# A depthwise convolution by token phases, a changed token selection and 20 stored weight chunks

### What does this kernel compute?

```python
def conformer_conv(u, conv_w, conv_b, conv_ln_g, conv_ln_b):
    a, g = u[..., :CONV_CHANNELS], u[..., CONV_CHANNELS:]
    h = a * jax.nn.sigmoid(g)
    h = lax.conv_general_dilated(
        h, conv_w[:, None, :].astype(h.dtype), window_strides=(1,), padding='SAME',
        dimension_numbers=('NWC', 'WIO', 'NWC'), feature_group_count=CONV_CHANNELS)
    h = h + conv_b
    h = layer_norm(h, conv_ln_g, conv_ln_b)
    return jax.nn.silu(h)

def expert_choice_moe(h, w_router, w_gate, w_up, w_down):
    B, S, D = h.shape
    capacity = CAPACITY_FACTOR * S // N_EXPERTS
    logits = jnp.einsum('bsd,de->bse', h, w_router).astype(jnp.float32)
    affinity = jax.nn.softmax(logits, axis=-1)
    gates, idx = lax.top_k(affinity.transpose(0, 2, 1), capacity)
    xg = jax.vmap(lambda hb, ib: hb[ib])(h, idx)
    a = jnp.einsum('becd,edf->becf', xg, w_gate)
    u = jnp.einsum('becd,edf->becf', xg, w_up)
    y = jnp.einsum('becf,efd->becd', jax.nn.silu(a) * u, w_down)
    y = y * gates[..., None].astype(y.dtype)
...
def reference(x, positions, ...):
    h = layer_norm(x, emb_ln_g, emb_ln_b)
...
        proj = jnp.einsum('bsd,df->bsf', h, w_in[l])
        attn_out = mla_attention(proj[..., :c1], proj[..., c1:c2], proj[..., c2:c3], positions, ...)
        conv_out = conformer_conv(proj[..., c3:], conv_w[l], conv_b[l], conv_ln_g[l], conv_ln_b[l])
        groups = jnp.concatenate([attn_out, conv_out], axis=-1)
        mix = jnp.einsum('bsf,fd->bsd', groups, w_o[l])
        h = layer_norm(DEEPNORM_ALPHA * h + mix, ln1_g[l], ln1_b[l])
        moe = expert_choice_moe(h, w_router[l], w_gate[l], w_up[l], w_down[l])
        h = layer_norm(DEEPNORM_ALPHA * h + moe, ln2_g[l], ln2_b[l])
```

### What does the change do?

The token order becomes phase order: x and the output are read and written as four phases (token 4a+f in phase f), and everything in between keeps that order. For the convolution, 4 phases x 32 channels make the 128 rows; 16 groups of channels, 9 shifts each, with matrices of 4x4 blocks of 32x32 diagonals: 144 products of 512 columns. The gated input (`hst`) is brought into that layout by 16 DMAs, and the result (`ct2`) back by 16 more. The first latent block of s2 moves into s1, ahead of the convolution; the norm of the convolution is done once over all 16 groups after it. Some weights are loaded into buffers of x and so wait for these. The selection counts straight into bf16, makes the next candidates from terms prepared ahead, moves three preparations into the loop, and sums the masks with 17 wide products, not 136 narrow ones. Chunks 28 and 46 leave `PRE`.

```diff
+NPH = 4
+TPH = S // NPH
+NG = 16
+NSH = 9
-PRE = [c for c in range(11, E * NCH) if c % 5 in (1, 3)]
-NC0, NC2, NC3 = 8, 10, 17
+PRE = [c for c in range(11, E * NCH) if c % 5 in (1, 3) and c not in (28, 46)]
+NC0, NC2, NC3 = 6, 8, 15
...
-    x_d = din("x", [S, D])
+    x_d = din("x", [S, D]).rearrange("(a f) d -> f a d", f=NPH)
...
+        def spread(b):
+            e.wait_ge(dve_hcp, 4 * b + 4)
+            for q in range(4):
+                e.dma_start(out=hph[b * 32:(b + 1) * 32, q::4, NSH // 2:NSH // 2 + TPH], in_=hst[b % 2][q * 32:(q + 1) * 32, :, :]).then_inc(ld_hph[b % 2], 16)
+
+        e.wait_ge(dve_hb, NT - 3)
         e.dma_start(out=wq_f[:], in_=wqb_d.rearrange("(k p) f -> p k f", p=128)).then_inc(ld_w, 16)
...
+        for b in range(4):
+            spread(b)
...
+        def diag(g, n=1):
+            e.tensor_tensor(out=Dg[g // 8][:, g % 8:g % 8 + n].rearrange("p g k c -> p (g k) c"), in0=eye32[:].unsqueeze(1).to_broadcast([128, n * NSH * NPH, 32]),
+                            in1=cw[:, g:g + n, :].rearrange("p g k -> p (g k)").unsqueeze(2).to_broadcast([128, n * NSH * NPH, 32]), op=ALU.mult).then_inc(dve_dg, n)
...
+    def sp_s1(e):
+        for p in range(4):
+            e.wait_ge(act_silu, NG)
+            for q in range(4):
+                e.dma_start(out=convT[q * 32:(q + 1) * 32, :, p * TPH:(p + 1) * TPH], in_=ct2[p * 32:(p + 1) * 32, q::4, 0:TPH]).then_inc(ld_conv_t, 16)
...
     def pe_s1(e):
         gate(e, end_s0)
+        e.wait_ge(pool_c, 4)
+        e.wait_ge(ld_wl, 16)
+        for c in range(4):
+            pe_latent(e, 0, c)
+        pe_sumsq_q(e, 0)
+        pe_latent(e, 0, 4)
         e.wait_ge(pool_edge, 2)
...
-                for k in range(31):
-                    i_ = e.matmul(bank(i % 2), lhsT=Dg[:, m * 31 + k, :], rhs=hcp[:, m, b * 512 + k:b * 512 + k + 512], start=(k == 0), stop=(k == 30))
...
+        for i in range(2):
+            e.wait_ge(ld_hph[i], 128)
+        for g in range(NG):
+            if g >= 2:
+                e.wait_ge(act_yc, g - 1)
+            for j in range(NSH):
+                i_ = e.matmul(bank(g % 2), lhsT=Dg[g // 8][:, g % 8, j * NPH:(j + 1) * NPH, :].rearrange("p d c -> p (d c)"), rhs=hph[:, g, j:j + TPH], start=(j == 0), stop=(j == NSH - 1))
+            i_.then_inc(pe_conv, 1)
+            if g == 1:
+                pe_sumsq_k(e, 0)
+        e.wait_ge(ld_const, 64)
+        e.wait_ge(dve_cs, n_adds)
+        e.matmul(bank(6), lhsT=ones32[:], rhs=ysum[:], start=True, stop=True)
+        e.matmul(bank(7), lhsT=ones32[:], rhs=qsum[:], start=True, stop=True).then_inc(pe_stat, 1)
...
+        for g in range(NG):
+            e.wait_ge(pool_cm if on_pool(g) else cv_mul, nth_mul(g))
+            e.activation(out=ct2[:, g, 0:TPH], in_=ych(g), func=AF.Silu, bias=clb[:, g:g + 1], scale=clg[:, g:g + 1]).then_inc(act_silu, 1)
...
             for j in range(3):
-                e.tensor_scalar(out=junk[j][:], in0=A8[:], scalar1=cand[:, j:j + 1], scalar2=None, op0=ALU.is_ge, op1=ALU.add, accum_out=cnt[:, j:j + 1]).then_inc(dve_tk, 1)
-            e.wait_ge(dve_tk, n + 3)
-            e.tensor_copy(out=cnt2[:], in_=cnt[:]).then_inc(dve_tk, 1)
+                e.tensor_scalar(out=junk[j][:], in0=A8[:], scalar1=cand[:, j:j + 1], scalar2=None, op0=ALU.is_ge, op1=ALU.add, accum_out=cnt2[:, j:j + 1]).then_inc(dve_tk, 1)
...
+            if i < NX:
+                e.scalar_tensor_tensor(out=cand[:], in0=nge[:].to_broadcast([128, 3]), scalar=step, in1=jthr[:], op0=ALU.mult, op1=ALU.add).then_inc(dve_tk, 1)
+                e.scalar_tensor_tensor(out=thr[:], in0=nge[:], scalar=step, in1=thr[:], op0=ALU.mult, op1=ALU.add).then_inc(dve_tk, 1)
...
-        for t in range(NT):
-            for t2_ in range(t + 1):
-                lhs = ustr[:] if t2_ == t else onesb[:]
-                i_ = e.matmul(bank(5)[:, t * 16:(t + 1) * 16], lhsT=lhs, rhs=mask_tok[:, t2_ * 16:(t2_ + 1) * 16], start=(t2_ == 0), stop=(t2_ == t))
+        e.matmul(bank(5)[:, 0:NT * E], lhsT=identb[:], rhs=mask_tok[:], start=True, stop=False, skip_group_check=True)
+        for k in range(1, NPH):
+            e.matmul(pos_ps[:, k:NPH, :, :], lhsT=identb[:], rhs=mtv[:, 0:NPH - k, :, :], start=False, stop=False, skip_group_check=True)
...
```

More of the change, by code:

```diff
@@ L74, in release, with view @@
             self.pending.append(self.live.pop(id(t)))
+    def view(self, name, shape, dtype, tiles, skip=0):
+        spans = sorted(self.live[id(t)] for t in tiles)
+        for (a0, a1), (b0, b1) in zip(spans, spans[1:]):
+            assert a1 == b0
+        nbytes = 2 if dtype == BF16 else 4
+        for d_ in shape[1:]:
+            nbytes *= d_
+        assert spans[0][0] + skip + nbytes <= spans[-1][1]
+        self.n += 1
+        return self.nc.alloc_sbuf_tensor_at("%s_%d" % (name, self.n), list(shape), dtype, offset=spans[0][0] + skip)
     def over(self, name, shape, dtype, tiles):
@@ L127, in build @@
     wkvb_d = din("w_kvb", [256, 1024])
[L128 to L131, removed]
+    cw_d = din("conv_w", [128, NG * NSH * NPH])
+    cb_d = din("conv_b", [128, NG])
+    clg_d = din("conv_ln_g", [128, NG])
+    clb_d = din("conv_ln_b", [128, NG])
     wo_d = din("w_o", [D, D])
@@ L162, in bankb, with token_rows @@
         return psum_b[:, i * 1024:(i + 1) * 1024]
+    def token_rows(rows, t):
+        return rows[t // 4, (t % 4) * 128:(t % 4 + 1) * 128, :]
     def gate(e, ends):
@@ L203, in build @@
     sinT = ar.alloc("sinT", [128, S], F32)
-    cw = ar.alloc("cw", [128, 4 * 31], F32)
-    Dg = ar.alloc("Dg", [128, 4 * 31, 128], BF16)
-    hcp = ar.alloc("hcp", [128, 4, S + 30], BF16)
+    Dg = [ar.alloc("Dg", [128, NG // 2, NSH * NPH, 32], BF16) for _ in range(2)]
     hT = ar.alloc("hT", [128, 8, S], BF16)
+    hph = ar.alloc("hph", [128, NG, HW], BF16)
+    hst = [ar.alloc("hst", [128, 4, TPH], BF16) for _ in range(2)]
+    NR1 = 8
+    xta = [ar.alloc("xt", [128, D], F32) for _ in range(NR1)]
+    wq_f = ar.view("wq_f", [128, 3, 768], F32, xta[0:3])
+    wkv_f = ar.view("wkv_f", [128, 2, 1024], F32, xta[3:5])
+    NHB = 4
     sig = [ar.alloc("sig", [128, 512], F32) for _ in range(2)]
@@ L215, in build @@
     rsc = [ar.alloc("rsc", [128, 512], F32) for _ in range(2)]
-    NR1 = 8
-    NHB = 4
-    xta = [ar.alloc("xt", [128, D], F32) for _ in range(NR1)]
+    cw = ar.alloc("cw", [128, NG, NSH * NPH], F32)
     hb = [ar.alloc("hb", [128, D], BF16) for _ in range(NHB)]
@@ L250, in build @@
     pool_edge = sem("pool_edge")
+    ld_hph = [sem("ld_hph%d" % i) for i in range(2)]
     dve_dg = sem("dve_Dg")
@@ L347, in glu @@
             e.wait_ge(act_sig, it + 1)
[L348 to L352, removed]
+            if b >= 2 and m == 0:
+                e.wait_ge(ld_hph[b % 2], 64)
+            e.tensor_tensor(out=hst[b % 2][:, m, :], in0=bank((it % 2) * 2), in1=sig[it % 2][:], op=ALU.mult).then_inc(dve_hcp, 1)
+        def diag(g, n=1):
+            e.tensor_tensor(out=Dg[g // 8][:, g % 8:g % 8 + n].rearrange("p g k c -> p (g k) c"), in0=eye32[:].unsqueeze(1).to_broadcast([128, n * NSH * NPH, 32]),
+                            in1=cw[:, g:g + n, :].rearrange("p g k -> p (g k)").unsqueeze(2).to_broadcast([128, n * NSH * NPH, 32]), op=ALU.mult).then_inc(dve_dg, n)
         stats(0)
         stats(1)
-        e.wait_ge(ld_cw, 16)
-        e.wait_ge(ld_id, 16)
-        diag(0)
+        e.wait_ge(ld_cw, 32)
+        diag(0, 4)
         stats(2)
@@ L392, in dve_s0 @@
         apply(1)
-        diag(1)
+        diag(4, 2)
         for b in range(4):
             glu(4 * b)
+            if b:
+                diag(3 * b + 3)
             glu(4 * b + 1)
+            if b:
+                diag(3 * b + 4)
             if b < 2:
@@ L400, in dve_s0 @@
             glu(4 * b + 2)
+            if b:
+                diag(3 * b + 5)
             glu(4 * b + 3)
@@ L491, in build @@
-    ctmp = [ar.alloc("ctmp", [128, 512], F32) for _ in range(2)]
+    cqb = ar.alloc("cqb", [128, 3, 512], BF16, top=True)
+    ckvb = ar.alloc("ckvb", [128, 2, 512], BF16, top=True)
+    cqn = [ar.alloc("cqn", [128, 3, 512], BF16, top=True)]
+    ckvn = [ar.alloc("ckvn", [128, 2, 512], BF16, top=True)]
+    cqn.append(ar.alloc("cqn", [128, 3, 512], BF16, top=True))
+    ckvn.append(ar.alloc("ckvn", [128, 2, 512], BF16, top=True))
+    sqq = [ar.alloc("sqq", [128, 512], F32, top=True) for _ in range(3)]
@@ new lines, in build @@
+    sqa = ar.alloc("sqa", [128, 512], F32, top=True)
+    rq = ar.alloc("rq", [128, 512], F32, top=True)
+    rk = ar.alloc("rk", [128, 512], F32, top=True)
+    yc = [ar.alloc("yc", [128, NG // 2, TPH], F32), ar.view("yc", [128, NG // 2, TPH], F32, xta[0:4])]
+    NYQ = 4
+    ysq = [ar.view("ysq", [128, TPH], F32, [xta[4]], 2048 * i) for i in range(2)]
+    ysq += [ar.view("ysq", [128, TPH], F32, [cqn[1], ckvn[1]], 2048 * i) for i in range(2)]
+    ysum = ar.view("ysum", [128, TPH], F32, hst, 0)
@@ L493, in build @@
+    qsum = ar.view("qsum", [128, TPH], F32, hst, 2048)
```

(269 more changed lines are left out.)

279 lines of the change are left out of this document (76 added, 203 removed).

### What did one profiled run look like?

One profiled execution on the slowest core, in us unless ns is written; L12 is line 12 of the kernel. 1 busy time (PEld: TensorE's weight loads), 2 busy tenths in 40 slices (PEclk: granted clock), 3 DMA queues, 4 the chain that ended last, 5 costly groups with the idle time before them and its releaser, 6 DMA issues.

```text
span 1993.0 us, 32455 instructions; the slowest of 8 cores (1971.7 to 1993.0 us)
## 1 busy us (share of the span) xinstructions
PE 1556.5 (78%) x12294; PEld 1055.7 (53%) x12470; DVE 629.5 (32%) x1488; ACT 707.1 (35%) x1051; POOL 243.1 (12%) x258
## 2 busy tenths in 40 slices
PE   3999788668777886199859799698889969879950
PEld 2444333345554443177737577576767757657730
DVE  7543367413223664611101121112111211111118
ACT  2613456679996453022202111121212212112216
POOL 0201100201001565001001101010010110001000
PEclk8999989889999998599979899899999989989985
DMA  8899999999996999899999999999999999999947
GB/s 196 164 110 110 113 111 112 158 160 132 110 113 127 137 132 174 166 141 166 200 195 205 197 198 211 222 194 201 207 198 228 197 196 207 211 211 183 234 106 296
DMA packets 49639, 345.15 MB, mean 173 GB/s; under 512 B 7104, under 2 KB 8512, under 8 KB 27472
## 3 DMA queue, kind: packets, MB, share of 16 engines
q0 software_dynamic: 31440, 242.64, 80.9%
q1 hardware_dynamic: 18048, 100.43, 15.4%
HBM read 514.29 MB, written 102.76 MB: 310 GB/s over the span
## 4 chain that ended last, share of the span: by engine, by line
PE 58%; ACT 14%; issue 9%; DVE 9%; another core or an unknown queue 5%; DMA 3%; POOL 1%; DVEq 0%; ACTq 0%; SPq 0%; POOLq 0%
PE ps L1559 11%; PE ps L1561 11%; PE ps L1540 11%; PE ps L1576 10%; ACT ptb L1066 9%; PE ps L535 4%; DMA moe_acc<-yg,idxi 3%; PE ps L1234 1%; PE ps L461 1%; PE ps L463 1%; PE ps L1251 1%; PE ps L1030 1%; DVE junk L1442 1%; PE ps L726 1%
## 5 line engine op out<-in xcount | busy, mean ns | idle before, releaser
L1644 DVE TENSOR_TENSOR actT<-ps,sa 128x256 bf16<-128x256 f32 x256 | 108.8, 425 | 867.5 <-ACT sa L1604 851.3
L1559 PE MATMUL ps<-xgT,wgu 128*128 128x256 bf16 x2048 | 273.7, 278 | 111.7 <-DMA wgu<-w_gu 94.2
L1604 ACT ACTIVATE sa<-ps 128x256 f32<-128x256 f32 x256 | 98.1, 383 | 674.8 <-PE ps L1561 674.7
L1559 PEld LDWEIGHTS ps<-xgT,wgu 128*128 128x128 bf16 x2048 | 201.9, 100 | 191.2 <-issue 125.3
L1561 PE MATMUL ps<-xgT,wgu 128*128 128x256 bf16 x2048 | 273.9, 278 | 0.0
L1576 PE MATMUL ps<-wdb,actT 128*128 128x512 bf16 x929 | 245.5, 386 | 18.2 <-DMA wdb<-w_down 10.9
L1066 ACT ACTIVATE ptb<-ps 128x1536 bf16<-128x1536 f32 x171 | 230.9, 1522 | 26.6 <-PE ps L1030 26.5
L1540 PE MATMUL ps<-Pm,h1b 128*128 128x256 bf16 x2048 | 228.9, 274 | 0.0
L1561 PEld LDWEIGHTS ps<-xgT,wgu 128*128 128x128 bf16 x2048 | 204.4, 100 | 27.3
L1540 PEld LDWEIGHTS ps<-Pm,h1b 128*128 128x128 bf16 x2048 | 201.7, 99 | 27.7
L1030 PE MATMUL ps<-qT,kT 128*128 128x512 bf16 x469 | 132.9, 388 | 53.6 <-ACT ptb L1066 35.1
(11 more groups left out here) (237 smaller groups left out, 1506.7 us busy)
## 6 DMA issues: line engine op xcount, KB each, us to landing
wgu<-w_gu POOLq DMA_DIRECT2D x42, 2048.0 KB, 54.9
w_gu_bf<-w_gu POOLq DMA_DIRECT2D x22, 2048.0 KB, 85.7
wgu<-w_gu_bf SPq DMA_DIRECT2D x22, 2048.0 KB, 22.8
wdb<-w_down POOLq DMA_DIRECT2D x42, 1024.0 KB, 60.7
w_down_bf<-w_down POOLq DMA_DIRECT2D x22, 1024.0 KB, 97.5
wdb<-w_down_bf SPq DMA_DIRECT2D x22, 1024.0 KB, 32.1
xt<-x SPq DMA_DIRECT2D x16, 512.0 KB, 7.8
xs<-x POOLq DMA_DIRECT2D x16, 512.0 KB, 26.0
```

What stands on the lines that cost most here:

```text
L1559: e.matmul(gb[:, 0:CAP], lhsT=wgu[s][:, 0, k, j * 128:(j + 1) * 128], rhs=xgT[:, k, :], start=(k == 0), stop=(k == 7))
L1604: e.activation(out=sa[ft % 2][:], in_=bank(4 + ft % 2)[:, 0:CAP], func=AF.Silu).then_inc(act_sa, 1)
L1644: e.tensor_tensor(out=actT[n % 4][:], in0=bank(4 + ft % 2)[:, CAP:2 * CAP], in1=sa[ft % 2][:], op=ALU.mult).then_inc(dve_at, 1)
```

### How long did it take before?

| | us |
|---|---|
| device time, median of 3 (2005.85 to 2018.15) | 2010.83 |
| the profiled execution's own time | 1994.09 |
| span of its slowest core (8 cores: 1971.7 to 1993.0) | 1993.0 |
| TensorE busy | 1556.5 (78%) |
| ScalarE busy | 707.1 (35%) |
| VectorE busy | 629.5 (32%) |

### Faster or slower?

Slower: a run takes 4.4% more time than it did.

The changed kernel takes 2097.88 us (median; 2097.3 to 2098.64), against 2009.03 us of the kernel before in the same comparison: a ratio of 1.0435, with a 95% interval of 1.0399 to 1.047. It is slower by 89 us. The profiled execution took 2097.3 us (span 2096.2 us; 1993.0 us before). Some executions, whatever the kernel, fall into a slower state of the chip; the times and ratios given here are of the others.

A forecast was written before the change was run, and what follows sets the result against it. The prediction took TensorE's path and the full DMA engines to bound the kernel; 39 us of saved DMA time plus 15 us of filled dip made 54 us, the rest returning as weight waits: 1957 us, between 1925 and 1985.

The forecast's parts named there:

- The latents that fill the wait for the re-layout: On TensorE's path around the convolution: latents fill the wait for its re-laid-out input, gaining 15 us, partly lost to the later norm.
- The way to a slower end: 32 re-layout transfers crawl behind the casts and late x rows stall the projection: about 2030 us; slower by over 1%, chance 0.05.
- The convolution's 144 products at 32 us: Convolution on TensorE: 486 products cost 107.7 us, 0.222 us each; 144 would cost 32, saving about 75 us.
- TensorE free to reach the experts 85 to 95 us earlier: TensorE's path ahead of the experts: could reach them some 85 to 95 us earlier, but the DMA engines can't follow that far.
- A token selection shorter by 12 us: Token selection, whose rounds hold TensorE for 41.3 us: the change there gains 12 us.
- Two chunks fewer in the list of stored chunks save 39 us of DMA time: Weight casting: two chunks cast on their way in, not memory to memory, save 2 x (28 + 9.6 - 18) = 39 us.
- The 983 us that the prediction leaves to the software queue: Software DMA queue: 173 MB in 983 us left after 22 casts, the basis of the estimated cost of a chunk cast on its way in.
- the 18 us that it estimates for a chunk: DMA cost of a 3.15 MB weight chunk cast on its way in: about 18 us, against 28 plus 9.6 us through memory.
- The idle dip of the DMA engines at the start of the projection, 15 us, can be filled: DMA share dips to 0.69 at 600 to 650 us; casting that runs into the output projection fills it, gaining some 15 us.

### Why was the prediction wrong?

The change was forecast to gain 54 us, to 1957 us; it lost 89, and 2097.88 us lie outside the range.

The main cause is that the 32 small transfers that bring the convolution's input into phase order and its result back share the DMA engines with the weight casts. TensorE waited 89.6 us for the first 16, and attention started at 450.9 us, not 373.3. With these transfers taken out (the convolution then works on zeros; its products take 378 ns, the median, in both) and everything else of the change in place, the ratio to the kernel before was 0.9917 in place of 1.0435: they cost about 5.2%, or 104 us, more than the whole loss.

The time is lost on the DMA engines. By the medians of the eight cores, the packets of the two large queues took 1907 us before and 1907 us after, and the rest of the span, in which the engines had nothing from them, was 72 us before and 175 us after: the casts and loads that follow are issued only when the stages ahead of them are done. Without the re-layout transfers it was 1884 us of packets and a rest of 82 us.

- **"The latents that fill the wait for the re-layout", a gain of 15 us: this step failed.** The first latent block was moved ahead of the convolution, and the prediction took for granted that the wait for the re-laid-out input is as short as these products; the sum that gave 54 us had no term for the transfers. In the changed kernel the latents ended at 147.5 us and the input was there at 237. The trace of before had the evidence against it, a DMA share of 0.99 to 1.01 in every 50 us from 100 to 350. The prediction called the DMA engines full, but drew that on the casts and weight loads and not on the new transfers. No transfer of before ran from tile to tile beside the casts, so there was no row for their price. With the casts moved behind them, the transfers of the input landed in 4.0 us (median).
- **The way to a slower end was named, and priced and weighted too low.** Re-layout transfers that crawl behind the casts were given 2030 us, and a slower end a chance of 0.05. They crawled twice, at the input and on the return (303 to 371 us), and then left the queue empty: 5 packets in all from 372 to 449 us, because the loads that follow are issued only when attention starts.
- **The convolution's 144 products at 32 us: right.** They took 33.3 us.
- **TensorE free to reach the experts 85 to 95 us earlier: not reached, even without the transfers.** With them taken out, attention started 71 us sooner than before, and the experts (median of the cores) 43 us, at 813 us against 856, with a wait of 37.6 us for rows of x in between.
- **A token selection shorter by 12 us: about right, and not seen in the time.** From its first to its last step it took 42.5 us (860.1 to 902.6), not 51.9; then VectorE waited 7.7 us for rows still being stored.
- **Two chunks fewer in the list of stored chunks save 39 us of DMA time: right only while the queue never runs dry.** With the re-layouts gone, 20 chunks against 22 made 36 us, and the packets of the two queues took 1884 us against 1924. In the kernel before, the list alone made it slower by 0.58%, about 12 us: the DMA share then was only 0.36 and 0.48 in the 100 us around the start of attention, and the experts took 1083 us, not 1050. So the part of the loss that lies in the experts (1086 us) comes with the list: without the transfers they still took 1079. The 983 us that the prediction leaves to the software queue besides the 22 casts come out as about 995 from its rows (80.9% of 1993 us, less 22 x 28); the 18 us that it estimates for a chunk stay.
- **The idle dip of the DMA engines at the start of the projection, 15 us, can be filled: not a gain by itself.** Without the transfers the dip was full (a share of 0.98), but with casts ahead of the rows of x that the projection needed, and TensorE waited 37.6 us. The rest of the change, free of re-layouts, gained 0.83%, some 17 us, and not the 54 us of the sum. This wait is large enough to make up the difference, but no run took it away.

The casts' hold on the small transfers is seen in the packets: while TensorE waited, 877 packets of the re-layout queue ran beside 886 cast packets of 1.58 us each. The Trainium skill (DMA: Bandwidth & Descriptors, Queues, rings and completion order) says that each DMA engine goes round between the queues that it has work for, a packet at a time. The trace of the first re-layout agrees, and so does that of the same transfers in packets of 4 KB, where 320 packets ran beside 361 and the wait fell from 89.6 to 22.6 us. The return of the result in 1 KB rows doesn't come out one for one: 2304 packets ran beside 576.

### What carries over to other kernels?

Where the DMA share was 1.00, a transfer between tiles wasn't priced by its bytes: in three re-layouts of four, its packets times the packet that stands between two of them came near its time (by estimates from their windows 87 of 89 us, 29 of 35 and 72 of 84). Before a step is put on the path of such a transfer, read which queue is full at that moment, and how long its packets are. Moving the long casts behind the transfers freed them and only moved the wait, because the loads of the next stages came from the same queue as the casts: with that order the kernel took 2102.27 us, with two new waits of 89.3 and 53.4 us. In a kernel whose DMA engines are full, price a change by the time in which it leaves them without work.

### What did the runs show of the hardware?

- The 128 KB transfers of the return, between tiles, landed in 2.7 us (median) with nothing beside them and in 47.3 us beside casts from memory to memory.
- Three of the four re-layouts that ran beside casts moved about one packet for each cast packet (877 to 886, 320 to 361 and 768 to 839). The fourth, the return in 1 KB rows, moved 2304 packets beside 576, and so was no slower (68 us) than the return in 4 KB rows (84 us). What sets that ratio wasn't tried.
- Small loads issued on GpSimd's queue behind eight chunks of casting landed after 151.8 us (4 KB) and 164.4 us (64 KB, the router's weights), and VectorE waited 98.4 us for them. In the changed kernel, which issued no such run of casts ahead of them, the router's weights landed after 25.9 us.
